# Two column blocks of the gate and up product by seven half products instead of eight

**Trace summary.** How to read it: one execution, slowest core, us unless ns; L and a number is a source line. 1 busy time by engine, 2 the same in 40 slices (tenths; PEclk the granted TensorE clock), 3 DMA queues, 4 the chain that set the end, 5 groups by cost and what they waited for, 6 DMA issues and landing times.

```text
span 510.0 us, 6953 instructions
## 1 busy us (share of the span) xinstructions
PE 501.7 (98%) x2464; PEld 409.7 (80%) x2464; DVE 335.2 (66%) x461; ACT 278.7 (55%) x361; POOL 102.9 (20%) x191
## 2 busy tenths in 40 slices
PE   8999999999999999999999999999999999999994
PEld 5888888888888888887787887888888888888883
DVE  4687556656566476788986875666565565474765
ACT  5784454443544366877675655544534543443747
POOL 1304232222220202220421020232222322120200
PEclk9999999999999999999999999999999999999998
DMA  7999888687778857749466849897778868648402
GB/s 257 379 303 369 268 248 256 212 230 241 220 253 293 263 196 256 299 151 333 111 222 208 286 162 335 274 279 219 227 245 254 244 222 231 224 137 276 158 8 82
DMA packets 77289, 120.25 MB, mean 236 GB/s; under 512 B 6190, under 2 KB 44760, under 8 KB 77136
## 3 DMA queue, kind: packets, MB, share of 16 engines
q1 hardware_dynamic: 67776, 93.34, 57.6%
q0 software_dynamic: 9184, 26.25, 15.1%
q10 hardware_dynamic: 304, 0.33, 0.2%
HBM read 107.56 MB, written 13.91 MB: 238 GB/s over the span
## 4 chain that ended last, share of the span: by engine, by line
PE 95%; DVE 2%; DMA 1%; ACT 1%; issue 0%; POOL 0%; ACTq 0%; DVEq 0%
PE acc L638 90%; PE side L638 2%; PE turn L638 2%; PE turn L678 1%; DMA h_in<-h_dram 1%; DMA h_dram<-h_sq 1%; DVE w_lo L1459 0%; ACT w_hi L1098 0%; DVE hT_lo L1477 0%; DVE h_sq L1495 0%; DVE h L1518 0%; DVE h L1935 0%; DVE gate L1934 0%; ACT res L1432 0%; DVE hT_lo L1530 0%
## 5 line engine op out<-in xcount | busy, mean ns | idle before, releaser
L1459 DVE TENSOR_TENSOR w_lo<-raw,w_hi 128x2048 fp32r<-128x2048 f32 (+1 forms) x86 | 191.1, 2225 | 92.5 <-ACT w_hi L1098 92.4
L1098 ACT ACTIVATE w_hi<-raw 128x2048 fp32r<-128x2048 f32 (+1 forms) x86 | 160.3, 1867 | 103.6 <-PE acc L638 103.3
L638 PE MATMUL acc<-w_hi,hT_hi 128*128 128x512 f32 x496 | 194.5, 393 | 0.5 <-ACT w_hi L1346 0.3
L638 PE MATMUL acc<-w_hi,hT_lo 128*128 128x512 f32 x496 | 193.1, 390 | 0.0
L638 PE MATMUL acc<-w_lo,hT_hi 128*128 128x512 f32 x496 | 193.0, 389 | 0.0
L638 PEld LDWEIGHTS acc<-w_hi,hT_hi 128*128 128x128 f32 x496 | 93.0, 188 | 21.9 <-issue 1.9
L638 PEld LDWEIGHTS acc<-w_hi,hT_lo 128*128 128x128 f32 x496 | 93.1, 188 | 19.6
L638 PEld LDWEIGHTS acc<-w_lo,hT_hi 128*128 128x128 f32 x496 | 93.1, 188 | 19.0 <-DVE w_lo L1857 0.4
L547 POOL DMA_DIRECT2D act_in<-act_dram x92 | 50.1, 551 | 118.9 <-DMA act_dram<-act_sq 117.4
L638 PE MATMUL acc<-w_hi,a_hiT 128*128 128x512 f32 x176 | 68.5, 389 | 0.0
L638 PE MATMUL acc<-w_lo,a_hiT 128*128 128x512 f32 x176 | 68.5, 389 | 0.0
(11 more groups left out here) (207 smaller groups left out, 342.2 us busy)
## 6 DMA issues: line engine op xcount, KB each, us to landing
raw<-in_ffn_w_gu SPq DMA_DIRECT2D x82, 512.0 KB, 5.2
raw<-in_ffn_w_down SPq DMA_DIRECT2D x40, 512.0 KB, 5.3
raw<-in_w_in SPq DMA_DIRECT2D x24, 512.0 KB, 5.8
act_dram<-act_sq POOLq DMA_DIRECT2D x23, 256.0 KB, 5.5
act_in<-act_dram POOLq DMA_DIRECT2D x92, 64.0 KB, 3.6
raw<-in_w_out SPq DMA_DIRECT2D x8, 512.0 KB, 5.3
raw<-in_w_ple_gate SPq DMA_DIRECT2D x8, 512.0 KB, 5.1
raw<-in_ffn_w_gu SPq DMA_DIRECT2D x10, 256.0 KB, 6.0
```

The lines of the kernel that those rows point to most:

```text
L638: return nc.tensor.matmul(o, lhsT, rhs, start=start, stop=stop, skip_group_check=True)
L1098: A(hi, raw[:, slot, :nk * N], ACT.Copy).then_inc(hi_ready, 1)
L1459: V.tensor_tensor(lo, raw[:, slot, :nk * N], hi.bitcast(F32), ALU.subtract).then_inc(lo_ready, 1)
```

**Timings so far.**

| | us |
|---|---|
| time, median of 3 runs (511.78 to 512.44) | 511.87 |
| span of the profiled execution | 510.0 |
| TensorE (PE) busy | 501.7 (98%) |
| VectorE (DVE) busy | 335.2 (66%) |
| ScalarE (ACT) busy | 278.7 (55%) |
| chain that ended last | PE 95%, DVE 2%, DMA 1%, ACT 1% |

**Task.**

```python
def swiglu(x, w_gu, w_down):              # x 256 x 1024, w_gu 1024 x 5632, w_down 2816 x 1024
    gate, up = jnp.split(x @ w_gu, 2, axis=-1)
    return (jax.nn.silu(gate) * up) @ w_down

h = h + 0.5 * swiglu(rmsnorm(h, ffn1_norm), ffn1_w_gu, ffn1_w_down)
h = h + hybrid_mixer(rmsnorm(h, mix_norm), w_in, ...)          # gated linear attention and softmax attention
h = h + 0.5 * swiglu(rmsnorm(h, ffn2_norm), ffn2_w_gu, ffn2_w_down)
h = h + jax.nn.sigmoid(rmsnorm(h, ple_norm) @ w_ple_gate) * (p @ w_ple_proj)
return rmsnorm(h, final_norm)
```

**Modification.** Blocks 6 and 7 of both gate and up products become one product of a 256 x 1024 by a 1024 x 1024 matrix, cut in two along tokens, along the 1024 rows and along the columns. Seven half products replace the eight (the four units of the two blocks did two token halves each). Four of the seven take a sum of activation quarters, which VectorE forms once per gate and up product (`x_sums_of`, then split in a rounded part and a remainder), and four take a difference of weight quarters, which VectorE forms in place in raw (`w_sum`) before the split. So there are seven split units where four were. The results gather in three PSUM banks (turn and side) and three SBUF tiles, with copies of running sums by ScalarE and one matmul per product that clears a bank. The seven "s" units stand between ordinary units ("n"), from unit 7 to unit 19. The loops over blocks are unrolled. All later units are renumbered by three for each gate and up product, some small constants move in SBUF, and in the second product the loads of p_nat and the final gain move behind block 7. All that is cut from the diff here.

```diff
+GU_ITEMS = [("n", 2, 0), ("n", 2, 1), ("n", 3, 0), ("s", 0), ("n", 3, 1), ("s", 1), ("n", 4, 0), ("s", 2), ("n", 4, 1),
+            ("s", 3), ("n", 5, 0), ("s", 4), ("n", 5, 1), ("s", 5), ("n", 8, 0), ("s", 6), ("n", 8, 1), ("n", 9, 0),
+            ("n", 9, 1), ("n", 10, 0), ("n", 10, 1)]
+GU_ITEMS = [("p", q) for q in range(4)] + GU_ITEMS
+ITEM = {item: i for i, item in enumerate(GU_ITEMS)}
+SIX, SEVEN = 6, 7
+LAST_ITEM = {b: ITEM["n", b, 1] for b in (2, 3, 4, 5, 8, 9, 10)} | {SIX: ITEM["s", 5], SEVEN: ITEM["s", 6]}
+
...
+        p5 = at("p5", 54, [P, N])
+        c22 = at("c22", 38, [P, N])
+        c12 = at("c12", 36, [P, N])
+        x_full = at("x_full", 14, [P, KC, T])
+        raw_s = at("raw_s", 14, [P, CH * N])
+        sT_hi = at("sT_hi", 56, [P, 4, N], F32R)
+        sT = at("sT", 64, [P, 4, N])
+        sT_lo = at("sT_lo", 64, [P, 4, N], F32R)
...
+        bank_a, bank_b, bank_c = turn[:, 0, :], turn[:, 1, :], side[:, 0, :]
+
+
+        def gate_src(f, b, m):
+
+            if b in (SIX, SEVEN):
+                return [[bank_a, bank_c], [c12[:], c22[:]]][b - SIX][m]
+            return acc[:, 2 * ((B_GU[f] + b) % 2) + m, :]
+
+
+        def quad(f, q):
+
+            if q == "22":
+                return raw_s[:]
+            return raw[:, (U_GU[f] + (3 if q == "11" else 5)) % RING, :]
+
+        def raw_of(u):
+
+            if u in S_UNITS:
+                f, j = S_UNITS[u]
+                return quad(f, ("11", "11", "11", "12", "12", "11", "22")[j])
+            return raw[:, u % RING, :chunks_of(u) * N]
...
+                gu_unit(f, 3, 0)
+                sp.wait_ge(lo_ready, U + 4)
+                gu_quad(f, "11")
+                gu_unit(f, 3, 1)
+                sp.wait_ge(lo_ready, U + 6)
+                gu_quad(f, "12")
+                gu_unit(f, 4, 0)
+                sp.wait_ge(sT_set, f + 1)
+                gu_quad(f, "22")
+                gu_unit(f, 4, 1)
+                for kh in range(2):
+                    gu_unit(f, 5, kh)
+                sp.wait_ge(lo_ready, U + ITEM["s", 3] + 1)
+                gu_quad(f, "21")
+                for b in range(8, NB):
+                    for kh in range(2):
+                        gu_unit(f, b, kh)
...
+            def product(f, j):
+
+
+                u = U_GU[f] + ITEM["s", j]
+                slot = u % RING
+                bank = [bank_a, bank_b, bank_b, bank_c, bank_a, bank_c, bank_b][j]
+                first = j < 2
+
+                def lhs(k):
+                    if j in (0, 4, 5):
+                        c, m = [(0, 0), (4, 0), (4, 1)][(0, 4, 5).index(j)]
+                        return from_hT(c + k, m)
+                    i, r = (1, 2, 3, 6).index(j), slice(k * P, (k + 1) * P)
+                    return sT_hi[:, i, r], sT_lo[:, i, r]
+
+                pe.wait_ge(lo_ready, u + 1)
+                if j == 1:
+                    pe.wait_ge(sT_lo_set, f + 1)
+                if j == 2:
+                    pe.wait_ge(seeded, 2 * f + 1)
+                    mm(bank_c, hT_hi[:, 0, 0:P], w_hi[:, slot, 0:N], True, True)
+                    ins = None
+                if j == 3:
+                    pe.wait_ge(seeded, 2 * f + 2)
+                if j == 5:
+                    pe.wait_ge(c22_set, f + 1)
+                for k in range(CH):
+                    l_hi, l_lo = lhs(k)
+                    ins = exact3(bank, l_hi, l_lo, w_hi[:, slot, k * N:(k + 1) * N], w_lo[:, slot, k * N:(k + 1) * N],
+                                 first and k == 0, k == CH - 1)
+                ins.then_inc(unit_done, 1)
...
+                hi(6)
+                gated(f, 1)
+                hi(7)
+                act_e.wait_ge(sT_set, f + 1)
+                A(sT_hi[:], sT[:], ACT.Copy).then_inc(sT_hi_set, 1)
+                hi(8)
+                gated(f, 2)
+                hi(9)
+                part(f, 0)
+                hi(10, 11)
+                gated(f, 3)
+                hi(12)
+                part(f, 1)
+
+                act_e.wait_ge(unit_done, U + ITEM["s", 1] + 1)
+                A(p5[:], bank_b, ACT.Copy).then_inc(p5_set, 1)
+                act_e.wait_ge(p5_set, f + 1)
+                A(bank_b, bank_a, ACT.Copy).then_inc(seeded, 1)
+                hi(13, 14)
+
+                act_e.wait_ge(unit_done, U + ITEM["s", 2] + 1)
+                A(bank_c, bank_b, ACT.Copy).then_inc(seeded, 1)
+                hi(15)
+                gated(f, 4)
+                hi(16)
+                part(f, 2)
+                hi(17, 18, 19)
+                gated(f, 5)
+                hi(20)
+                part(f, 3)
+                hi(21)
+                gated(f, SIX)
+                hi(22)
+                part(f, 4)
+                gated(f, SEVEN)
+                hi(23)
+                part(f, 5)
...
+            def x_sums_of(f):
+
+
+                hi, lo = [x[:].rearrange("p c t -> p (c t)").bitcast(F32) for x in (hT_hi, hT_lo)]
+                V.tensor_tensor(x_full[:].rearrange("p c t -> p (c t)"), hi, lo, ALU.add).then_inc(x_sums, 1)
+                x11, x12, x21, x22 = [x_full[:, c:c + 4, m * P:(m + 1) * P] for m in range(M) for c in (0, 4)]
+                s1, s2, s3, s4 = [sT[:, i, :].rearrange("p (c t) -> p c t", c=4) for i in range(4)]
+                dve.wait_ge(x_sums, 3 * f + 1)
+                V.tensor_tensor(s1, x21, x22, ALU.add).then_inc(x_sums, 1)
+                V.tensor_tensor(s3, x11, x21, ALU.subtract)
+                dve.wait_ge(x_sums, 3 * f + 2)
+                V.tensor_tensor(s2, s1, x11, ALU.subtract).then_inc(x_sums, 1)
+                dve.wait_ge(x_sums, 3 * f + 3)
+                V.tensor_tensor(s4, x12, s2, ALU.subtract).then_inc(sT_set, 1)
+                dve.wait_ge(sT_hi_set, f + 1)
+                V.tensor_tensor(sT_lo[:], sT[:], sT_hi[:].bitcast(F32), ALU.subtract).then_inc(sT_lo_set, 1)
+
+            def w_sum(f, i):
+
+
+                if i == 0:
+                    dve.wait_ge(quad_in["12"], 32 * f + 32)
+                    dve.wait_ge(lo_ready, U_GU[f] + ITEM["s", 0] + 1)
+                    out, a, b = quad(f, "11"), quad(f, "12"), quad(f, "11")
+                elif i == 1:
+                    dve.wait_ge(quad_in["22"], 32 * f + 32)
+                    dve.wait_ge(lo_ready, U_GU[f] + ITEM["s", 1] + 1)
+                    out, a, b = quad(f, "11"), quad(f, "22"), quad(f, "11")
+                elif i == 2:
+                    out, a, b = quad(f, "12"), quad(f, "22"), quad(f, "12")
+                else:
+                    dve.wait_ge(quad_in["21"], 32 * f + 32)
+                    dve.wait_ge(lo_ready, U_GU[f] + ITEM["s", 2] + 1)
+                    out, a, b = quad(f, "11"), quad(f, "12"), quad(f, "11")
+                V.tensor_tensor(out, a, b, ALU.subtract).then_inc(w_sums, 1)
...
+                lo(6)
+                gated(f, 1)
+                lo(7)
+                act_squares(f, 1)
+                x_sums_of(f)
+                w_sum(f, 0)
+                lo(8)
+                gated(f, 2)
+                lo(9)
+                act_squares(f, 2)
+                part(0)
+                w_sum(f, 1)
+                lo(10)
+                w_sum(f, 2)
+                lo(11)
+                gated(f, 3)
+                lo(12)
+                act_squares(f, 3)
+                part(1)
+                lo(13, 14, 15)
+                gated(f, 4)
+                lo(16)
+                act_squares(f, 4)
+                part(2)
+                w_sum(f, 3)
+
+                dve.wait_ge(unit_done, U + ITEM["s", 3] + 1)
+                dve.wait_ge(p5_set, f + 1)
+                V.tensor_tensor(c22[:], bank_c, p5[:], ALU.add).then_inc(c22_set, 1)
+                lo(17, 18, 19)
+                gated(f, 5)
+                act_squares(f, 5)
+                lo(20)
+                part(3)
+                lo(21)
+                gated(f, SIX)
+                act_squares(f, SIX)
+                lo(22)
+                part(4)
+
+                dve.wait_ge(unit_done, U + ITEM["s", 6] + 1)
+                V.tensor_tensor(c12[:], bank_b, p5[:], ALU.add).then_inc(c12_set, 1)
+                lo(23)
+                gated(f, SEVEN)
+                act_squares(f, SEVEN)
+                part(5)
```

More of the change, by code:

```diff
@@ L51 @@
 DOWN_CH = [4, 4, 4, 4, 4, 2]
[L52 to L57, removed]
+U_GU = [0, 53]
+U_DOWN = [25, 78]
+U_WIN = 37
+U_WOUT = 49
+U_PROJ = 90
+U_GATE = 92
 GATE_UNITS = [(0, 0), (1, 0), (0, 1), (1, 1)]
@@ L60 @@
 H_TRIPS = [(1, 0), (1, 1), (2, 1), (3, 0), (3, 1)]
-UNITS = 90
+UNITS = 96
 B_GU = [0, 21]
@@ new lines @@
+GU_ITEMS = [("p", q) for q in range(4)] + GU_ITEMS
+ITEM = {item: i for i, item in enumerate(GU_ITEMS)}
+SIX, SEVEN = 6, 7
+LAST_ITEM = {b: ITEM["n", b, 1] for b in (2, 3, 4, 5, 8, 9, 10)} | {SIX: ITEM["s", 5], SEVEN: ITEM["s", 6]}
+MIX = {
+    (38, 3): ["lr_a"],
+    (39, 3): ["lr"],
+    (40, 0): ["T_r", "z"],
+    (43, 0): ["lv0"],
+    (43, 1): ["T_k0", "T_k1"],
+    (43, 3): ["sc0.0", "sc0.1"],
+    (44, 1): ["sc1.0", "sc1.1"],
```

(194 more changed lines are left out.)

58 lines of the change are left out of this document (6 added, 52 removed).

**Predicted.** TensorE was taken to set the pace in both gate and up products, with VectorE's added work making units late: 511.9 - 5.0 + 8.0 + 3.8 = 518.7, stated as 518.0 us, 8 times in 10 between 512.3 and 523.0.

**Outcome.** Run time went up by 1.0%.

The changed kernel takes 517.34 us (median of 4 runs, 516.88 to 517.53) against 511.99 us before on the same chip: 5.35 us slower, ratio 1.0102, 95% interval 1.009 to 1.0115. The forecast was 518.0 us.

The account below looks back on a forecast made before the run.

Parts of the forecast that it names:

- The gain, 5.0 us: Both gate and up products: each sheds 12 matmuls and gains one, 11 x 0.227 = 2.5 us, 5.0 us in all.
- Unit 8 of the first product: First product, behind unit 7: VectorE's sums, first difference and remainder make unit 8 come 4.7 us late.
- VectorE is still catching up: First product: unit 3 ends near 30.4, but unit 7's remainder only at 38.7 and block 1's turn at 40.2 us.
- the second product's unit 8: Second product: unit 8 ready 19.6 us after unit 3, where TensorE wants it at 19.0.
- Unit 10: Behind another weight difference, unit 10 is 1 us late.
- unit 17: Behind the last weight difference and a ScalarE rounding, unit 17 is about 2.2 us late.
- The lateness of the first product: First product: lateness there sums to about 8 us, with unit 8 4.7 us late.
- that of the second: Second product: lateness at units 8, 10 and 17, together 3.8 us.
- VectorE's prices: VectorE's added work per product: weight differences 2.28 us each, quarter-sized sums 0.65 us each.
- the ring: Might partly absorb the late queue: 518.7 became 518.0 us. Opposite case: larger lead, kernel at 508.5 us; chance of faster 0.14.

Follow-up runs that it names:

- the other order: Changed kernel with unit 8 rounded and its remainder written during VectorE's wait for the rounded sums, unit 10's remainder before the second weight difference; 515.45 us, ratio 1.0066.

**Why the prediction was right, and which steps missed.**

**The main cause.** The kernel is slower because VectorE's added work, the sums of activation quarters above all, comes due faster than TensorE's pace allows. The 22 matmuls fewer are worth about 5 us: with the activation sums and the weight differences both left out the kernel took 507.37 us against 512.09 before. With the activation sums alone left out it took 506.92, and with the weight differences alone left out 509.58. Kept, sums and differences cost 10.0 us by the times (517.34 - 507.37). By the profiles it is 10.4 us: each product has 2.5 us of matmuls fewer, and yet the first down product begins 4.9 us later, and the way from it to the second takes 0.5 us longer. The gain pays 5.0 of that. In the changed kernel the chain that ended last runs through the first product like this (start, length, piece):

```profile
39.99 2.18 DVE x_full L1722
...
46.67 1.90 ACT w_hi L1215
...
49.01 2.28 DVE raw L1752
51.30 2.01 DVE w_lo L1605
...
57.73 2.20 DVE raw L1752
59.94 2.20 DVE w_lo L1605
...
70.78 2.21 DVE w_lo L1605
73.01 0.37 SPq L489
73.42 6.36 DMA raw<-in_ffn_w_gu
79.80 1.93 ACT w_hi L1215
...
88.28 2.21 DVE raw L1752
90.52 1.93 ACT w_hi L1215
92.47 2.31 DVE w_lo L1605
94.82 3.02 PE side L718 x12
```

From 40 to 94.8 us there is no TensorE in it. Up to 73.0 us it follows VectorE's queue, of which ScalarE's rounding is a small part; then the last weight quarter is loaded into a slot that only now is free, and rounding, remainder, difference, rounding and remainder follow one upon another until unit 17 can start. Without any wait, at the full clock, TensorE would have been there at 87.7 us: unit 7, the first half product, would let the next matmul start at 49.4, and behind it stand five ordinary units of 5.44 us, four half products of 2.72 and a clearing matmul of 0.23.

**The gain, 5.0 us.** The forecast took 11 matmuls of 0.227 us per product. The kernel without the sums and differences gained 4.7 (3.8 to 5.5). Right.

**Unit 8 of the first product, the ordinary one behind the first half product, late by 4.7 us.** It waited 4.0 us. (The forecast's own terms give less than 4.7: VectorE is done with the turn of block 1 at 40.2, needs 9.1 us for the sums and 4.6 for the first difference and the remainder, which is 53.9 us, and TensorE wants the unit at 49.4; that is 4.5.) The reason given, that VectorE is still catching up after unit 3 there and not in the second product, holds: the second product's unit 8 waited 0.48 us where 0.6 was forecast.

**Unit 10 (behind the second difference) late by 1 us in each product, unit 17 (behind the last) by 2.2 us.** Mis-sized: unit 10 did not wait in the first product and waited 0.24 us in the second; unit 17 waited 1.1 and 1.5 us. The lateness of the first product, 8 us forecast, measured 7.4; that of the second, 3.8 forecast, measured 3.0.

**VectorE's prices.** The forecast took 2.28 us for a float32 difference of 2048 columns and 0.65 for one of 512. The trace has 2.28 and 0.69. The Trainium skill, on the page "VectorE: DVE Perf Modes", in the section "The perf-mode tier table", gives 2293 ns for a float32 tensor_tensor of 2048 elements out of SBUF, at 1x; the trace agrees with its 2.28 us.

**The missed step: the waits as separate terms, and no term for the clock or the load.** For the first product the forecast added waits of 4.7, 1 and 2.2 us for units 8, 10 and 17 as if each were a cost of its own, and it had nothing for the clock, which fell to half behind the first wait and stretched unit 8 by 1.7 us. The waits came to 5.1 us. That the first product's lateness was met within 0.6 us is thus partly luck: waits nearly 3 us too long stood for a slow clock and two restarts that had no term. With 15 more matmuls in the wait before unit 8 the clock stayed full there and unit 8 took 5.57 us, yet the kernel took 517.13 us against 517.34, and unit 17 waited 1.8 instead of 1.1 us. With the remainder of unit 8 taken ahead of the remainder of the sums, its wait went, and four others of 4.6 us came, the longest for a copy by ScalarE that stood behind the rounding of a late weight difference; the kernel took 515.45 us. In the changed kernel the waits are one lateness of VectorE, seen at whichever unit TensorE reaches first, and the slow clock of the first product was for the most part absorbed by it: with the clock full the down product began 0.3 us earlier.

**What bounds the end of the stretch.** Two paths lead to unit 17 of the first product. By VectorE's it can start at 94.8 us. TensorE's own, with the wait of 4.0 us before unit 8 and the slow clock, gets there 1.1 us earlier. The later one counts. With the last weight difference moved ahead of two small operations that nothing waits for at once, VectorE was in time, both waits for unit 17 went, and the kernel took 514.75 us. That is 2.6 us less than the change, and 2.9 if each is compared with the kernel before on its own chip. Now TensorE's path was the later one and the slow clock counted in full: unit 8 took 7.38 us instead of 5.44, and from it to unit 17 the chain had TensorE alone. What was left of the loss, 2.4 us, lay in the first product, 3.6 us slower by its wait and its clock; the second was 1.2 us faster than before. Whether both edits together, the more matmuls and the earlier difference, would have gained more was not tried.

The load of the last weight quarter in VectorE's path took 6.4 us in the profile of the change, 6.0 with the 15 more matmuls, and 5.3 with the other order and with the last difference earlier. The forecast had no term for it. Why it varies stays open, so how much of the gain of those two orders is the order's and how much the load's is not separated.

**The time.** It came out 0.7 us below the forecast of 518.0. The forecast's sum was 518.7, and the 0.7 us that it took off for the ring were worked out from no row.

**What to carry to other kernels.**

A fast algorithm for a matrix product trades TensorE's time for sums, and here every sum is as wide as a whole unit's split on VectorE: four differences and three more remainders of 2.2 us and 7 us of activation sums per product (44.7 us in both), to save 2.5 us of matmuls in each. An engine that is 66% busy on average has room for that only if the added work is spread over the whole product, so compare what each engine must finish by each unit, not busy shares. Add up lateness at the last unit before the queue recovers, not wait by wait, and look there first for links to shorten. Then work out the next latest path, as it takes over as soon as the first is shortened.

**What the runs showed that was not expected.**

An idle stretch of 4.0 us on TensorE (changed kernel, first product) was followed by 3.4 us at a granted clock of 0.50, and so were one of 3.92 us with the last difference earlier and one of only 1.77 us with 15 more matmuls in the first product's wait (second product). Idle stretches of 2.13 us (weight differences left out) and 2.57 us (other order) were not. So the length of the gap alone doesn't say whether the clock falls. It may differ even between executions of one kernel: with the weight differences left out one run of six took 511.38 us at a mean granted clock of 0.994, the others 509.14 to 509.76 at 0.997 to 0.999. What decides it was not tried.

At half clock matmuls of 512 columns started 0.43 us apart (55.04, 55.47), and at full clock 0.227 us. The Trainium skill, "TensorE: Matmul & The Clock Gate", section "Wait — 56ns, not 53.3ns?", has 426.7 ns at 1.2 GHz, and the trace agrees; at 2.4 GHz it has 215.7 ns, where this kernel's rounded float32 matmuls show 227, and the measurement decides.
